# Expert layer: the picked rows of 128 tokens gathered one by one, dense passes for the other 384

## The edit

The 128 first tokens are now done apart, and the dense passes, the gate groups, and the activations written out and read back are for 384 tokens (six groups). A step gathers one pick of each of the 128 tokens, one token a partition, so that there are 128 steps for u and 128 for v. The buffers for gathered rows stay four for u and six for v. The table of picks is spread by one DMA of 128 partitions, and the fold matrix is the identity. `SETS`, `STEP0` and `set_of` allow more than one set of tokens; here there is one.

```diff
--- before.py
+++ after.py
@@ -24,8 +24,11 @@
 UH = 4
 WT, WBLK = 4, 64
 HOTS, GBUF = 4, 3
-LONE, ROWS_U, ROWS_V = 64, 4, 6
-SD, STEPS = S - LONE, S // 8
+SETS = ((0, 128, 1),)
+LONE = sum(n for _, n, _ in SETS)
+STEP0 = [0, P]
+STEPS, ROWS_U, ROWS_V = STEP0[-1], 4, 6
+SD = S - LONE
 FT = 2816 // P
 GH, GDV = 4, 256
 DH = 8
@@ -960,17 +963,18 @@
         G_hi, G_lo = [sb(sc, "gated_" + x_, [P, GBUF, SD], F32R) for x_ in ("hi", "lo")]
         v_rows = [sb(sc, f"v_row{x_}", [P, D]) for x_ in range(ROWS_V)]
     with ExitStack() as sc:
-        sb(sc, "peer_before_rows", [P, 2 * NKEY * WBLK])
-        h_rows = sb(sc, "h_rows", [P, D])
+        sb(sc, "peer_before_rows", [P, max(2 * NKEY * WBLK, 2 * 4 * SD + 4 * SD + 3 * GBUF * SD + ROWS_V * D)])
+        h_rows = [sb(sc, f"h_rows{x_}", [P, D]) for x_ in range(len(SETS))]
         row_0 = sb(sc, "u_row0", [P, D])
-        pick_tab, pick_tmp = [sb(sc, "pick_" + x_, [P, 3, STEPS]) for x_ in ("table", "second_half")]
-        pick_at = sb(sc, "pick_index", [P, 2 * STEPS])
+        pick_tab = sb(sc, "pick_table", [P, 3, STEPS])
+        pick_all = sb(sc, "pick_by_token", [P, 3, P])
+        pick_at = sb(sc, "pick_index", [P, P])
         row_dot, row_act, row_gate = [sb(sc, "row_" + x_, [P, STEPS]) for x_ in ("dot", "gelu", "gate")]
-        fold = sb(sc, "fold", [P, LONE])
+        fold = [sb(sc, f"fold{x_}", [P, n_]) for x_, (_, n_, _) in enumerate(SETS)]
     m.close()
     u_rows = [row_0[:, :], gate_left[:, :, :].rearrange("p v s -> p (v s)"),
               norm_sq[:, :, :].rearrange("p v s -> p (v s)"), norm_rs[:, :, :].rearrange("p v s -> p (v s)")]
-    h_twice = row_0[:, :].rearrange("p (k c t) -> p k c t", k=KT, c=2)
+    h_again = [x_.rearrange("p (k s) -> p k s", k=KT) for x_ in (u_rows[0], u_rows[2])]
     row_sum = h_rows
     g2 = T[:, 2, :, :].rearrange("p n (h k) -> p (n h) k", k=TOPK)
     W_dram = nc.dram_tensor("gates_dram", (NKEY // 4, P, BLOCKS, 4, WBLK), F32, kind="Internal").ap()
@@ -989,7 +993,7 @@
     R_ONCE = 1
     r_dot, r_sum = ln_sq, ln_sum
     R_MANY = KT
-    r_half, R_HALF = m1_pos, 16
+    r_spread, R_SPREAD = m1_pos, 16 + 16 * sum(x_ for _, _, x_ in SETS)
     rv_in = [sem(f"expert_row{x_}") for x_ in range(ROWS_V)]
     ru_in, RV_IN = rv_in[:ROWS_U], [16 * (STEPS // ROWS_U) * (x_ < ROWS_U) for x_ in range(ROWS_V)]
     v_g, v_hi, v_lo, v_out, v_add = sems("v_", "gated", "gated_hi", "gated_lo", "out", "added")
@@ -1016,6 +1020,10 @@
         return range(GROUPS * (j - first) // n, GROUPS * (j - first + 1) // n)
 
     DOTS_FROM, SUMS_FROM, SUMS_TO = TURN + 12, 4, NKEY - TAIL - 4
+
+    def set_of(s):
+
+        return sum(s >= x for x in STEP0[1:-1])
 
     def dots_after(j):
 
@@ -1046,11 +1054,13 @@
                 x2 = (U_hi, U_lo) if i < UNNORMED else (Hh, Lo)
                 mm = product3(e, PS[:, i % 2, ts], w2, k, (x2[0][:, k, ts], x2[1][:, k, ts]), k == 0, k == KT - 1)
             mm.then_inc(slot_done, 1)
-            if kind == "u" and j == TURN + 2:
-                e.wait_ge(r_h, R_ONCE + 1)
-                for k in range(KT):
-                    mm = e.transpose(PS[:, 2 + k // 4, k % 4 * P:(k % 4 + 1) * P], row_0[:, k * P:(k + 1) * P], ident)
-                mm.then_inc(r_turned, 1)
+            for x in range(len(SETS)):
+                if kind == "u" and j == TURN + 2 + 2 * x:
+                    e.wait_ge(r_h, R_ONCE + x + 1)
+                    e.wait_ge(r_rows, R_ONCE + x)
+                    for k in range(KT):
+                        mm = e.transpose(PS[:, 2 + k // 4, k % 4 * P:(k % 4 + 1) * P], h_again[x][:, k, :], ident)
+                    mm.then_inc(r_turned, 1)
             if i == 0:
                 e.wait_ge(n_mm, 2 * KT - 1)
                 e.matmul(PS[:, 7, :], mean, norm_r2[:, :], start=True, stop=True).then_inc(n_mm, 1)
@@ -1080,11 +1090,13 @@
             banks = (2, 3, 4, 5, 6, 7, 0, 1) if js[0] == 0 else range(KT)
             turns = [(d, j) for d in banks for j in js]
             if js[0] == 0:
-                e.wait_ge(r_rows, R_ONCE + 1)
+                e.wait_ge(r_rows, R_ONCE + len(SETS))
             if len(js) > 1:
                 e.wait_ge(r_sum, R_MANY + STEPS)
-                for d in range(KT):
-                    e.matmul(PS[:, d, 0:LONE], row_sum[:, d * P:(d + 1) * P], fold[:, :], start=False, stop=False)
+                for x, (t0, n, _) in enumerate(SETS):
+                    for d in range(KT):
+                        e.matmul(PS[:, d, t0:t0 + n], row_sum[x][:, d * P:(d + 1) * P], fold[x][:, :], start=False,
+                                 stop=False)
             if len(js) > 1:
                 turns[:2 * TAIL] = [(d, j) for ks in (js[:2], js[2:]) for d in banks[:2] for j in ks]
             for d, j in turns:
@@ -1145,10 +1157,16 @@
             slot_hi(e, n_p + i + 2)
             if kind == "u" and j == TURN:
                 e.wait_ge(r_tab, R_ONCE + 1)
-                e.dma_start(pick_tab[LONE:, :, :], pick_tmp[0:LONE, :, :]).then_inc(r_half, 16)
-            if kind == "u" and j == TURN + 3:
-                e.wait_ge(r_turned, R_ONCE + 1)
-                e.activation(h_rows[:, :], PS[:, 2:4, :].rearrange("p a s -> p (a s)"), ACT.Copy).then_inc(r_rows, 1)
+                for x, (t0, n, shares) in enumerate(SETS):
+                    for c in range(shares):
+                        e.dma_start(pick_tab[c * n:(c + 1) * n, :, STEP0[x]:STEP0[x + 1]],
+                                    pick_all[t0:t0 + n, :, c * P // shares:(c + 1) * P // shares])\
+                            .then_inc(r_spread, 16)
+            for x in range(len(SETS)):
+                if kind == "u" and j == TURN + 3 + 2 * x:
+                    e.wait_ge(r_turned, R_ONCE + x + 1)
+                    e.activation(h_rows[x][:, :], PS[:, 2:4, :].rearrange("p a s -> p (a s)"), ACT.Copy)\
+                        .then_inc(r_rows, 1)
             if i == len(BEFORE_V) - 2:
                 gated_high(0)
                 gated_high(1)
@@ -1190,9 +1208,9 @@
         e.wait_ge(s_lo, ORDINAL[n_p + 6])
         for n in range(n_p + 6, n_own):
             slot_lo(e, n)
-        e.wait_ge(r_half, R_HALF + 16)
+        e.wait_ge(r_spread, R_SPREAD)
         e.wait_ge(w_hot, 1)
-        e.wait_ge(r_rows, R_ONCE + 1)
+        e.wait_ge(r_rows, R_ONCE + len(SETS))
 
         def pick(table, s):
             return bass.IndirectOffsetOnAxis(ap=pick_tab[:, table, s:s + 1].bitcast(U32), axis=0)
@@ -1326,21 +1344,18 @@
         e.drain()
         e.tensor_tensor(g2, g2, view(gsum[:, :], [1, NB * PH], [0, TOPK]), ALU.mult).then_inc(t_step, 1)
         key1, key2, gate = (T[0:LONE, x, 0, :] for x in range(3))
-        at = pick_at[0:LONE, :]
-        e.tensor_scalar(at, key2, float(NKEY), float(n_v * NKEY), ALU.mult, ALU.add)
+        e.tensor_scalar(pick_at[0:LONE, :], key2, float(NKEY), float(n_v * NKEY), ALU.mult, ALU.add)
+        e.scalar_tensor_tensor(out=pick_all[0:LONE, 0, :].bitcast(U32), in0=key1, scalar=float(NKEY), in1=key2,
+                               op0=ALU.mult, op1=ALU.add)
         e.drain()
-        for half, to in enumerate((pick_tab, pick_tmp)):
-            ks = slice(half * STEPS, (half + 1) * STEPS)
-            e.scalar_tensor_tensor(out=to[0:LONE, 0, :].bitcast(U32), in0=key1[:, ks], scalar=float(NKEY),
-                                   in1=key2[:, ks], op0=ALU.mult, op1=ALU.add)
-            e.tensor_tensor(to[0:LONE, 1, :].bitcast(U32), at[:, ks], key1[:, ks], ALU.add)
-            ins = e.tensor_copy(to[0:LONE, 2, :], gate[:, ks])
-        ins.then_inc(r_tab, 1)
-        e.tensor_tensor(fold[:, :], ident[:, 0:LONE], ident[:, LONE:], ALU.add)
-        for x in range(2):
-            ins = e.tensor_tensor(h_twice[:, :, x, :], Hh[:, :, 0:LONE].bitcast(F32), Lo[:, :, 0:LONE].bitcast(F32),
-                                  ALU.add)
-        ins.then_inc(r_h, 1)
+        e.tensor_copy(pick_all[0:LONE, 2, :], gate)
+        e.tensor_tensor(pick_all[0:LONE, 1, :].bitcast(U32), pick_at[0:LONE, :], key1, ALU.add).then_inc(r_tab, 1)
+        for x, (t0, n, shares) in enumerate(SETS):
+            e.tensor_reduce(fold[x][:, :], ident.rearrange("p (c t) -> p t c", c=shares), AX.X, ALU.add)
+            high, low = (y[:, :, t0:t0 + n].bitcast(F32).unsqueeze(2).broadcast_to([P, KT, shares, n])
+                         for y in (Hh, Lo))
+            e.tensor_tensor(h_again[x].rearrange("p k (c t) -> p k c t", c=shares), high, low, ALU.add)\
+                .then_inc(r_h, 1)
         e.tensor_copy(iota_b[:, :], iota)
 
         def twice(row):
@@ -1386,9 +1401,10 @@
             for g in groups_after(n - n_v + NKEY):
                 one_hots(g)
             for s in dots_after(n - n_v + NKEY):
-                e.wait_ge(r_rows, R_ONCE + 1)
+                x = set_of(s)
+                e.wait_ge(r_rows, R_ONCE + x + 1)
                 e.wait_ge(ru_in[s % ROWS_U], 16 * (s // ROWS_U + 1))
```

(13 more changed lines are left out.)

## What the kernel has to compute

```python
def peer(h, w_pq, sub_keys, u_emb, v_emb):
    ...
    cand_idx = i_top[..., 0, :, None] * N_KEYS + i_top[..., 1, None, :]
    ...
    best, pos = lax.top_k(cand, PEER_TOPK)
    expert_idx = jnp.take_along_axis(cand_idx, pos, axis=-1)
    gate = jax.nn.softmax(best, axis=-1).astype(h.dtype)
    ...
    def chunk(args):
        hx, idx, g = args
        a = jax.nn.gelu(jnp.einsum("ced,cd->ce", u_emb[idx], hx), approximate=False)
        return jnp.einsum("ce,ced->cd", g * a, v_emb[idx])
```

## Baseline

| | before |
|---|---|
| time, median of 3 runs (lowest to highest) | 3343.58 us (3329.02 to 3345.01) |
| the profiled execution: its own time / its span | 3332.11 us / 3330.3 us |
| PE / PEld busy share of the span | 98% / 84% |
| DVE / ACT / POOL busy share | 62% / 37% / 32% |
| chain of waits: PE / DVE | 74% / 15% |
| mean ns of a weight load at L209, beside 512 or 448 columns | 188 |
| DVE, one step of the sum of v rows at L1422, in the timeline | 1.28 us |
| DMA over the span | 497.67 MB, 149 GB/s |

### Its profile

The page is one execution under the profiler, slowest core; times in us unless marked ns, Lnnn a source line. Parts: engine busy times, 40 slices in busy tenths (PEclk is TensorE's granted clock), DMA queues, the critical chain, the costliest instruction groups (busy, mean ns, idle before and its releaser), DMA issues.

```text
span 3330.3 us, 42954 instructions
## 1 busy us (share of the span) xinstructions
PE 3265.6 (98%) x16362; PEld 2786.8 (84%) x16362; DVE 2074.3 (62%) x3176; ACT 1240.3 (37%) x1834; POOL 1067.0 (32%) x507
## 2 busy tenths in 40 slices
PE   7999999999999999999999999999999999999998
PEld 5877788988898989899999988888678888888886
DVE  7899869998677675566566663212588756632205
ACT  3244633223333333333333353323445655333225
POOL 0011143442111121666666634443030000444432
PEclk9999999999999999999999999999999999999999
DMA  3211233334677888777777632222222222332222
GB/s 123 95 58 45 70 120 125 128 125 148 215 257 242 268 280 278 262 255 272 262 258 261 240 123 96 99 96 95 97 89 70 67 83 78 117 104 98 95 95 89
DMA packets 158521, 497.67 MB, mean 149 GB/s; under 512 B 14840, under 2 KB 43960, under 8 KB 158192
## 3 DMA queue, kind: packets, MB, share of 16 engines
q1 hardware_dynamic: 107968, 392.68, 34.6%
q0 software_dynamic: 18432, 67.12, 6.0%
q10 hardware_dynamic: 31920, 35.13, 3.0%
HBM read 431.88 MB, written 62.94 MB: 149 GB/s over the span
## 4 chain that ended last, share of the span: by engine, by line
PE 74%; DVE 15%; DVEq 4%; ACT 2%; ACTq 1%; issue 1%; DMA 1%; POOL 0%; SPq 0%; POOLq 0%
PE ps L209 43%; PE ps L1099 18%; PE ps L1489 6%; DVE conv_out L757 2%; PE ps L1076 2%; ACTq L1169 1%; DVEq L744 1%; PE ps L2498 1%; ACT slot_parts L193 1%; PE ps L1768 1%; DVE m_gates L2247 1%; DVE row_hot L1313 1%; DVEq L1301 1%; PE ps L1712 1%; PE ps L1854 1%
## 5 line engine op out<-in xcount | busy, mean ns | idle before, releaser
L209 PE MATMUL ps<-h_norm_hi,slot_parts 128*128 128x512 f32 (+1 forms) x4576 | 1404.8, 384 | 19.3 <-DVE slot_parts L197 9.5
L197 POOL TENSOR_TENSOR slot_parts<-ring,slot_parts 128x1024 fp32r<-128x1024 f32 x362 | 893.7, 2470 | 1478.8 <-ACT slot_parts L193 1477.9
L209 PEld LDWEIGHTS ps<-h_norm_hi,slot_parts 128*128 128x128 f32 x4576 | 862.3, 188 | 163.7 <-DVE slot_parts L197 13.0
L209 PE MATMUL ps<-x_low,slot_parts 128*128 128x512 f32 (+1 forms) x2224 | 843.4, 379 | 0.0
L193 ACT ACTIVATE slot_parts<-ring 128x1024 fp32r<-128x1024 f32 x560 | 589.9, 1054 | 498.3 <-DMA ring<-in_stream 329.3
L1099 PE MATMUL ps<-gated_hi,slot_parts 128*128 128x448 f32 x2048 | 582.9, 365 | 2.8 <-DVE gated_lo L1409 2.6
L197 DVE TENSOR_TENSOR slot_parts<-ring,slot_parts 128x1024 fp32r<-128x1024 f32 x198 | 242.7, 1226 | 420.9 <-ACT slot_parts L193 407.4
L209 PEld LDWEIGHTS ps<-x_low,slot_parts 128*128 128x128 f32 x2224 | 419.3, 189 | 60.9
L1099 PEld LDWEIGHTS ps<-gated_hi,slot_parts 128*128 128x128 f32 x2048 | 384.6, 188 | 34.6 <-issue 3.7
L1099 PE MATMUL ps<-gated_lo,slot_parts 128*128 128x448 f32 x1024 | 374.0, 365 | 0.0
L1401 DVE TENSOR_TENSOR gated<-gates_back,experts_back 128x448 f32<-128x448 f32 x128 | 169.2, 1323 | 240.6 <-DMA experts_back<-experts_dram 169.0
(11 more groups left out here) (437 smaller groups left out, 3824.1 us busy)
## 6 DMA issues: line engine op xcount, KB each, us to landing
ring<-in_stream SPq DMA_DIRECT2D x560, 512.0 KB, 4.0
experts_dram<-experts SPq DMA_DIRECT2D x64, 448.0 KB
gates_dram<-gates_by_key ACTq DMA_DIRECT2D x28, 1024.0 KB
gates_back<-gates_dram SPq DMA_DIRECT2D x32, 896.0 KB, 4.6
experts_back<-experts_dram SPq DMA_DIRECT2D x64, 448.0 KB
x_res<-in_xT SPq DMA_DIRECT2D x4, 512.0 KB, 8.2
x_res<-in_xT SPq DMA_DIRECT2D x1, 2048.0 KB, 8.3
x_dram<-x_res SPq DMA_DIRECT2D x4, 512.0 KB, 3.2
```

What stands on the lines that cost most here:

```text
L197: e.tensor_tensor(to[:, BUFFER[n], 1, :], ring[:, n % RING, :], to[:, BUFFER[n], 0, :].bitcast(F32), ALU.subtract).then_inc(s_lo, 1)
L209: mm = e.matmul(psum, w2[wv][:, k, :], x2[xv], start=start and v == 0, stop=stop and v == 2)
```

## On the chip

The edit saved 2.3% of the run time.

The changed kernel takes 3260.8 us (median of 4 runs, 3256.38 to 3266.31) against 3342.21 us before (now 4 runs, 3329.02 to 3345.01): a ratio of 0.9765, 95% interval 0.9735 to 0.9795, 81 us less. The profiled execution has a span of 3259.7 us against 3330.3 us.

The account below looks back on a forecast made before the run. PE was taken to set the pace, with weight loads as the matmul floor. From 3,344 us, 14 us of gain (columns, one-hot products) and 33 us of added stalls gave 3,363 us; predicted 3,360 us, range 3,285 to 3,410.

Parts of the forecast that it names:

- a weight load of 188 ns is the floor under a matmul: Expert-stage dense matmuls: each one's own 188 ns weight load, which does not shrink with columns, already sets their spacing.
- 64 columns fewer give 7 us: 6,144 dense matmuls cut from 448 columns by 64: gain about 7 us, instead of 149 us if columns set the spacing.
- the prediction's own split: Dense matmul spacing at 512 columns, 226.7 ns: 213.3 ns for columns at 2.4 GHz and 13.4 ns overhead.
- The extra rows: 64 more gathers and DVE row steps each for u and v: stalls of 25 us late u, 8 us v.
- The DMA share of the late u slots: Last 78 u slots, about 455 us: DMA share rises from 0.77 to about 0.95 with the added gathers.
- that of the v slots: v slots: DMA share rises from 0.75 to about 0.87 with 64 more gathers.
- The fewer one-hot products: Expert stage: one group of one-hot products fewer may give 5 to 10 us more.
- The other side: Dense matmuls: load no floor, 178 ns each, DMA takes back about 90 of 149 us; about 3,285 us; over 0.5% faster: 0.27.

## Looking back

### Why the prediction was wrong

**The cause of the outcome.** Forecast were 3,360 us (3,285 to 3,410), measured 3260.8 us. The kernel got 81 us faster (ratio 0.9765, 0.9735 to 0.9795) because its 6,144 dense matmuls got shorter with their columns. In the 128 v slots starts lie 173.3 ns apart with 384 columns and 202.5 ns with 448; in the late u slots (35 to 127) it is 175.7 and 202.4 ns in the mean. Taken for all 128 u slots and all 128 v slots, that offers 172 us. Two runs show that this is where the gain lies. The 384 columns with only as many row steps as before took 3186.83 us, 152 us less than before; the doubled row steps with 448 columns took 3389.45 us, 51 us more. The change pays both and keeps 81 us.

**The step that failed.** The prediction said that a weight load of 188 ns is the floor under a matmul, that 448 columns already stand on it, and that 64 columns fewer give 7 us. It rested on 202.5 ns being nearer to 188 + 13.4 than to 186.7 + 13.4, two sums that differ by 1.3 ns. The runs give 173.3 ns with the load still recorded at 188 ns: the records of successive loads overlap, so a record's length is not the time that a load keeps PE from the next matmul. The trace of the kernel before could have told this: in a later layer, with plain f32 operands, eight loads recorded at 192 ns each take 0.97 us together, so they start about 111 ns apart. By the prediction's own split, 384 columns are 160 ns and 13.3 ns of overhead, as 512 columns were 213.3 and 13.4; it was 448 columns that stood 2.4 ns above this, and why they did is open. The spacing goes with the columns down to 384; where its floor lies for these operands was not tried. The Trainium skill, "TensorE: Matmul & The Clock Gate", section "LDWEIGHTS (loading the stationary operand)", gives columns / 1.2 ns, an estimate of 107 ns for 128 columns. By that the load would be no floor here, which agrees with 173.3 ns and with the 111 ns of the other layer, but not with the recorded 188 ns. That one term was sized at 7 us instead of 172 us, and it decided the sign.

**The terms that were right, and how far.** The extra rows were forecast to cost 33 us of stalls, 25 in the late u slots and 8 in the v slots. With 448 columns kept, the slot that the forecast assumed, the late u slots took 35 us more and the v slots 9 us more. The second agreement is luck: PE was idle in the v slots for 3.5 us against 2.8 us before, and 5.8 of the 9 us came from matmuls 1.9 ns further apart. With the shorter slots of 384 columns the same rows cost 37 and 39 us, so the 8 us for the v slots were far too few for the change as it was made. The DMA share of the late u slots, forecast at about 0.95, came out at 0.91, that of the v slots, forecast at 0.87, at 0.87; with 448 columns kept both were 0.86. The fewer one-hot products were put at 5 to 10 us, as one group of 64 tokens, and are worth about 11 us, as 16 groups of four.

**The other side.** The prediction named the right way to be wrong: the load is no floor, matmuls fall to 178 ns, and DMA takes back about 90 of 149 us. Measured were 173.3 ns in the v slots and 172 us on offer, of which the kernel kept 81. But DMA alone is not what takes it back.

**What takes it back in the late u slots.** At the end of each block of 64 tokens ACT issues four 1 MB writes of gates one behind the other. With the gathers' load they hold it for 70.7 us over six blocks, against 41.4 us without the added rows; PE stood for 35 us in all at these ends, under 6 us before the change, and after one such stop of 7.1 us the next 7 us ran at a granted clock of 0.62. Spreading the writes over four slots brought this stretch from 514.0 to 490.4 us, PE's stops at these ends to under 4 us, and the kernel to 3242.85 us. With half of the gathers left out the stretch took 493.1 us, with half of DVE's row work left out 518.3 us, with both 477.3 us: most of the loss is DMA load acting through ACT's queue, and some 16 us come back only when DVE's added dot products go as well.

**What takes it back in the v slots.** Slots come 4.65 us apart where PE needs 4.16 us. DVE's operations on the gates take 0.55 us alone, but one that met POOL's low part took 2.76 us, and 65 of the 128 multiplications of the gates took more than 2 us (38 before). With a row step of 1.29 us in each slot, and with POOL issuing the gathers besides, DVE and POOL together fill the slot. Half of DVE's row work left out won 18 us, half of the gathers 7 us, both 39 us. The 7 us, from single executions, are not clear of noise. This fits two limits that lie close together, DVE with POOL and the arrival of data, where taking away one uncovers the other; it is not shown. How the rest is shared between them stays open, since the steps cut to 8 columns left the full ones at 2082 ns in the mean, and since a gather is work of POOL as well as DMA load. Another 23 us of the 88 us offered in the v slots are lost even without the added rows; their cause was not tried.

### What to carry to other kernels

An engine that is busy for 150 of 150 us has more than one candidate for its floor. Before one is believed because a difference of 1 ns fits it, look in the same trace for rows that would break it: here eight loads in 0.97 us did. Do not take a record that overlaps others for a time that they occupy the engine. When work moves from the engine that sets the pace to engines that have time, run the two halves of the change apart: here one gave 152 us and the other cost 51 us. Their sum would have been 101 us and the change kept 81, since the added rows cost 39 us in the shorter v slots and 9 us in the longer ones: the halves do not simply add. And after such a move, look at what else stands on the queues that got busier: a burst of DMA issues on a compute engine's queue, at whose ends PE had stopped for under 6 us in all, cost 24 us when DMA reached 0.91.

### What was not expected of the hardware

Issuing a DMA can hold the issuing engine for long: four writes of 1 MB held ACT for 5.4 to 9.2 us at a DMA share of 0.76 in the late u slots, and for 7.6 to 13.8 us at 0.91; issued one slot apart, 20 of 24 took under 0.4 us. The loads of weights are recorded at 188 ns with starts 173.3 ns apart, and in another layer at 192 ns with starts about 111 ns apart. And a DVE operation with two operands, beside a POOL operation of 2.51 us, ended 0.42 us after POOL's end, five times its length alone.
